# Two gate blocks moved behind the last keys and values, and memory attention as two chains, in a kernel of three transformer blocks

**Profiler page.** The page is one execution under the profiler, slowest core; times in us unless marked ns, Lnnn a source line. Parts: engine busy times, 40 slices in busy tenths (PEclk is TensorE's granted clock), DMA queues, the critical chain, the costliest instruction groups (busy, mean ns, idle before and its releaser), DMA issues.

```text
span 3461.8 us, 49439 instructions
## 1 busy us (share of the span) xinstructions
PE 3306.4 (96%) x20586; PEld 2949.8 (85%) x20586; DVE 2147.7 (62%) x2962; ACT 1445.3 (42%) x1846; POOL 181.1 (5%) x268
## 2 busy tenths in 40 slices
PE   7999999999999999999999898999969999999998
PEld 7988887778789999999999678886647999999786
DVE  6778767766656565555665556565465666666444
ACT  5433444445433333333333355442344444444343
POOL 1100000111000000000000000000000000000000
PEclk9999999999999999999999899999989999999999
DMA  7777765777767777776777466654216566666765
GB/s 272 250 239 248 225 182 177 242 265 235 224 188 238 216 216 222 219 225 210 217 225 218 153 199 190 173 155 115 80 43 206 155 183 184 184 184 183 227 193 158
DMA packets 412673, 685.29 MB, mean 198 GB/s; under 512 B 29424, under 2 KB 192240, under 8 KB 411680
## 3 DMA queue, kind: packets, MB, share of 16 engines
q1 hardware_dynamic: 377216, 551.90, 51.7%
q0 software_dynamic: 35232, 130.22, 12.3%
HBM read 671.52 MB, written 10.50 MB: 197 GB/s over the span
## 4 chain that ended last, share of the span: by engine, by line
PE 89%; DVE 5%; ACT 3%; issue 1%; DMA 1%; POOL 0%; ACTq 0%; DVEq 0%; POOLq 0%
PE lin L531 15%; PE lin L533 14%; PE lin L532 14%; PE lin L522 13%; PE lin L523 12%; PE lin L524 12%; DVE wlo L1433 1%; PE psS L689 1%; ACT whi L916 1%; PE psS L667 1%; PE psS L484 1%; PE psM L553 1%; PE psT L678 1%; PE psS L773 1%; PE psS L602 0%
## 5 line engine op out<-in xcount | busy, mean ns | idle before, releaser
L1433 DVE TENSOR_TENSOR wlo<-raw,whi 128x1024 fp32r<-128x1024 f32 (+2 forms) x1056 | 1279.5, 1213 | 1117.2 <-ACT whi L916 1114.5
L916 ACT ACTIVATE whi<-raw 128x1024 fp32r<-128x1024 f32 (+2 forms) x1056 | 1107.4, 1050 | 1574.3 <-PE lin L533 924.6
L522 PE MATMUL lin<-h2hi,whi 128*128 128x256 f32 x1408 | 399.7, 284 | 3.1 <-DVE h2lo L1454 3.1
L523 PE MATMUL lin<-h2lo,whi 128*128 128x256 f32 x1408 | 399.0, 283 | 0.0
L524 PE MATMUL lin<-h2hi,wlo 128*128 128x256 f32 x1408 | 399.0, 283 | 0.0
L522 PEld LDWEIGHTS lin<-h2hi,whi 128*128 128x128 f32 x1408 | 271.0, 192 | 3.5 <-DVE h2lo L1454 3.5
L523 PEld LDWEIGHTS lin<-h2lo,whi 128*128 128x128 f32 x1408 | 271.0, 192 | 0.0
L524 PEld LDWEIGHTS lin<-h2hi,wlo 128*128 128x128 f32 x1408 | 270.9, 192 | 0.0
L1522 DVE SCALAR_TENSOR_TENSOR acc_x<-raw_ada,csil,acc_x 128x512 f32<-128x512 f32 x360 | 268.2, 745 | 0.0
L522 PE MATMUL lin<-hbhi,whi 128*128 128x256 f32 x896 | 259.9, 290 | 3.0 <-DVE hklo L1465 3.0
L531 PE MATMUL lin<-whi,hahi 128*128 128x512 f32 x640 | 257.2, 402 | 4.6 <-DVE halo L1461 4.1
(11 more groups left out here) (463 smaller groups left out, 6674.1 us busy)
## 6 DMA issues: line engine op xcount, KB each, us to landing
raw_ada<-in_w_ada POOLq DMA_DIRECT2D x192, 512.0 KB, 5.1
raw<-in_w_kv SPq DMA_DIRECT2D x384, 256.0 KB, 3.1
raw<-in_w_up SPq DMA_DIRECT2D x176, 512.0 KB, 3.7
raw<-in_w_in_a SPq DMA_DIRECT2D x128, 512.0 KB, 4.2
raw<-in_w_in_b SPq DMA_DIRECT2D x96, 512.0 KB, 4.4
raw<-in_w_in SPq DMA_DIRECT2D x88, 512.0 KB, 3.8
raw<-in_w_down SPq DMA_DIRECT2D x88, 512.0 KB, 4.2
raw<-in_w_mem_kv SPq DMA_DIRECT2D x64, 512.0 KB, 4.7
```

The costliest lines, as they stand in the source:

```text
L522: nc.tensor.matmul(out, wh, xhi[:, k, :], start=begins, stop=False)
L523: nc.tensor.matmul(out, wh, xlo[:, k, :], start=False, stop=False)
L916: return nc.scalar.activation(out, in_, ACT.Copy)
L1433: nc.vector.tensor_tensor(wlo[:, j, 0:n], raw[:, u % RAW_SLOTS, 0:n], whi[:, j, 0:n].bitcast(F32), ALU.subtract).then_inc(*split.mark(u))
```

**Old kernel.**

| what | value |
|---|---|
| runs, median (three) | 3460.55 us |
| profiled execution | 3463.13 us |
| its span, first to last instruction | 3461.8 us |
| granted TensorE clock, mean | 0.979 |
| TensorE busy | 3306.4 us (96%) |
| VectorE busy | 2147.7 us (62%) |
| ScalarE busy | 1445.3 us (42%) |
| DMA, mean | 198 GB/s |

**Task.**

```python
for gi, (window, dil) in enumerate(DIL_CONFIG):        # three groups
    o, lse = dilated_group(q, kv[2*gi], kv[2*gi+1], dil, window // dil)
alpha = softmax(stack(lses)); o = sum(alpha[..., None] * stack(outs))
o_dil = o.reshape(B, S, DIL_W) * silu(gate_d)          # 16 heads of 128
o_mem = memory_branch(mq, gate_m, mem_n, w_mem_kv)     # 4 heads of 256
return x + concatenate([o_dil, o_mem], -1) @ w_out
```

**Change tried.** Four edits go together.

Two of the six blocks of `gates_b`, those of heads 8 to 15, become a job of their own, `late_b`, behind the last pair's keys and values. The attention of the last pair of heads is its side work, at two steps per unit, and so are the first two of the twelve turns of the mixture. Heads 8 to 15 write their output without the gate; a late block's gate goes to a buffer of its own, and VectorE multiplies it into the mixture once the four heads are done. The turned mixture gets another place, so that its first eight chunks lie where the keys' and values' input was and the rest where the queries' and gates' input was, which is needed until `late_b` ends (`Chunks`, `room_after`).

Memory attention of both layers becomes two chains, one for each token tile, each with buffers of its own and one PSUM bank for scores, transposes and output. `abreast` advances them in turn. In layer A two side steps of a chain lie between its sections, in layer B one; as the chains take turns, a chain's next section comes two units later in both. In layer B they begin behind 8 units of `gates_b`, which has 32 now.

```diff
-        ("gates_b", ..., blocks_of(4 * D + MEMW, MEMW) + blocks_of(3 * D, D)),
+        ("gates_b", ..., blocks_of(4 * D + MEMW, MEMW) + blocks_of(3 * D, MEMW)),
...
+        ("late_b", t["w_in_b"][0], KD, blocks_of(3 * D + MEMW, MEMW)),
         ("out_b", t["w_out_b"][0], KM, blocks_of(0, D)),
...
+        room_after = {("mix_b", 0): f"kv_b{DH - 2}", ("mix_b", 4): "late_b"}
...
+        def abreast(lane, parts, at_once):
+            lines = [[part] for part in parts]
+            while any(lines):
+                for first in range(0, len(lines), at_once):
+                    for line in lines[first:first + at_once]:
+                        yield from lane.advance(line)
+                    yield PAUSE
...
+        def pe_memory(tag, tt, gap):
...
+            for h in range(MH):
...
+                if h:
+                    yield from pe.wait_ge(mem_d, (tag, h - 1, tt, "out"))
+                for c in range(2):
+                    ins = nc.tensor.matmul(bank[:, 0:S], mqT[...], mkT[...], start=(c == 0), stop=(c == 1))
+                yield from pauses(gap)
+                yield from pe.wait_ge(mem_a, (tag, h, tt, "exp"))
+                for c in range(2):
+                    ins = nc.tensor.transpose(bank[:, S + c * P:S + (c + 1) * P], p_sb[...], ident[:, :])
+                yield from pauses(gap)
+                yield from pe.wait_ge(mem_d, (tag, h, tt, "turned"))
+                for c in range(2):
+                    ins = nc.tensor.matmul(bank[:, 0:MDH], pT_sb[...], mv[...], start=(c == 0), stop=(c == 1))
+                yield from pauses(gap)
...
-                yield from pe_memory_a()
+                yield from abreast(pe, [pe_memory("a", tt, 2) for tt in range(NT)], 1)
+                yield from pauses(2)
...
+            def memory_b():
+                yield from pauses(8)
+                yield from abreast(pe, [pe_memory("b", tt, 1) for tt in range(NT)], 1)
+                yield PAUSE
...
+            def first_mix():
+                yield from pe.wait_ge(dil_d, (DH - 1, 1, "out"))
+                for n in range(2):
+                    yield from pe_turn("mix_b", n)
+                    yield PAUSE
+            pe.side.append(first_mix())
+            yield from pe_linear("late_b", (hbhi, hblo), "hb", rate=2)
             yield from pe.drain(pe.side)
-            yield from pe.wait_ge(dil_d, (DH - 1, 1, "out"))
...
-            yield from pe_linear("out_b", (bhi, blo), "mix_b", True)
+            yield from pe_linear("out_b", (bhi, blo), "mix_b", True, begun=2)
...
+        def act_finish_late_b(block):
+            yield from act.wait_ge(lin, block.units[-1])
+            if block.number:
+                yield from act.wait_ge(gated, (0, 1))
+            for tt in range(NT):
+                ins = nc.scalar.activation(gate_b[:, tt, :], lin_bank[block.bank][tt][:, :], ACT.Sigmoid)
...
+        def dve_finish_late_b(block):
...
+            yield PAUSE
+            for tt in range(NT):
+                yield from dve.wait_ge(taken_a, (block.job, b) if tt else (block.job, b, 0))
+                ins = nc.vector.tensor_tensor(gate_b[:, tt, :], lin_bank[block.bank][tt][:, :], gate_b[:, tt, :], ALU.mult)
...
+            yield from dve.wait_ge(dil_d, (DH // 2 + 4 * b + 3, 1, "out"))
+            for tt in range(NT):
+                yield from dve.wait_ge(taken_d, (block.job, b) if tt else (block.job, b, 0))
+                nc.vector.tensor_tensor(mix_b[:, tt, c], mix_b[:, tt, c], gate_b[:, tt, :], ALU.mult)
...
+                    if h < DH // 2:
+                        ins = nc.vector.scalar_tensor_tensor(out=dst, in0=psS[:, 0, 0:P], ..., in1=dst, op0=ALU.mult, op1=ALU.mult)
+                    else:
+                        ins = nc.vector.tensor_scalar(dst, psS[:, 0, 0:P], stat((*key, "1/sum")), None, ALU.mult)
```

More of the change, by code:

```diff
@@ L76, in also, with __init__, __getitem__ @@
         self.at[event] = self.value
+class Chunks:
+    def __init__(self, *tiles):
+        self.tiles = tiles
+    def __getitem__(self, index):
+        rows, chunk, columns = index
+        first = chunk.start if isinstance(chunk, slice) else chunk
+        for tile in self.tiles:
+            n = tile.shape[1]
+            if first < n:
+                if isinstance(chunk, slice):
+                    return tile[rows, first:first + chunk.stop - chunk.start, columns]
+                return tile[rows, first, columns]
+            first -= n
+            chunk = slice(chunk.start - n, chunk.stop - n) if isinstance(chunk, slice) else chunk - n
+        raise IndexError(index)
 class Lane:
@@ L464, in pe_rows_ready @@
             elif name == "mix_b":
[L465 removed]
+                if c < DH // 2:
+                    yield from pe.wait_ge(dil_d, (c + 1, 1, "out"))
+                elif c < DH:
+                    yield from pe.wait_ge(gated, (c // 4 - 2, 1))
+                else:
+                    yield from pe.wait_ge(mem_d, ("b", n - RH, 1, "out"))
             elif name == "mix_c":
@@ L589, in pe_retention @@
             yield PAUSE
[L591 to L621, removed]
@@ L665, in pe_dilated @@
                         yield from pe.wait_ge(dil_d, (h, 0, "out") if tt else (h - 1, 1, "out"))
+                    else:
+                        for n in range(NT):
+                            yield from pe.wait_ge(mem_d, ("b", MH - 1, n, "out"))
                     for g in range(NG):
@@ L1358, in act_program, with first_mix @@
                 act.side.append(act_dilated(h))
+            def first_mix():
+                yield PAUSE
+                for n in range(2):
+                    yield from act_pair("mix_b", n)
+                    yield PAUSE
+            act.side.append(first_mix())
+            yield from act_linear("late_b", act_finish_late_b, rate=2)
             yield from act.drain(act.side)
+            yield from act.drain(act.post)
             def ctx_norm():
@@ new lines, in dve_memory @@
+                yield from pauses(gap)
+                yield from dve.wait_ge(mem_a, (tag, h, tt, "exp"))
+                nc.vector.reciprocal(stat((*key, "1/sum")), stat((*key, "sum"))).then_inc(*mem_d.mark((tag, h, tt, "inverse")))
+                yield from dve.wait_ge(mem_p, (tag, h, tt, "turned"))
+                nc.vector.tensor_copy(pT_sb[:, :], bank[:, S:2 * S]).then_inc(*mem_d.mark((tag, h, tt, "turned")))
+                yield from pauses(gap)
+                while (job, first + h // 2) not in taken_d.at:
+                    yield PAUSE
@@ new lines, in dve_memory @@
+                yield from dve.wait_ge(taken_d, (job, first + h // 2))
+                yield from dve.wait_ge(mem_p, (tag, h, tt, "out"))
+                yield from dve.wait_ge(mem_d, (tag, h, tt, "inverse"))
+                dst = mix[:, tt, 2 * MEMW + h * MDH:2 * MEMW + (h + 1) * MDH]
+                nc.vector.scalar_tensor_tensor(out=dst, in0=bank[:, 0:MDH], scalar=stat((*key, "1/sum")), in1=dst, op0=ALU.mult, op1=ALU.mult
+                                               ).then_inc(*mem_d.mark((tag, h, tt, "out")))
@@ L2073, in dve_program, with first_mix @@
                 dve.side.append(dve_dilated(h))
+            def first_mix():
+                yield PAUSE
+                for n in range(2):
+                    yield from dve_pair("mix_b", n)
+                    yield PAUSE
+            dve.side.append(first_mix())
+            yield from dve_linear("late_b", dve_finish_late_b, rate=2)
             yield from dve.drain(dve.side)
+            yield from dve.drain(dve.post)
             def ctx_norm():
```

165 lines of the change are left out of this document (82 added, 83 removed).

**Estimate beforehand.** TensorE was taken to bound the kernel, so other engines matter only where it waits. Savings 19.4 + 9.4 + 8.5 = 37.3 us took the profiled 3463.13 to 3425.8, as run median 3423; range 3412 to 3440.

**Effect.** The kernel now needs 1.4% less time.

Four runs after the change have a median of 3415.61 us (3411.43 to 3416.43), four of the kernel before on the same chip 3460.94 us (3457.47 to 3464.13): a ratio of 0.9863, 95% interval 0.9848 to 0.9878. That is 45.3 us faster, 7.4 us under the forecast of 3423 and inside its range. The profiled executions stand 3463.13 - 3416.43 = 46.7 us apart; against this the 37.3 us of the forecast are measured.

The account below looks back on a forecast made before the run.

Parts of the forecast that it names:

- the three stretches named: Memory attention of layer A, the bare end of layer B's gates (12.81 us), the last pair's bare 35.89 us.
- Late gate blocks, forecast 19.4 us: Moving 16 gate units behind the last keys and values covers the last pair's bare 35.89 us; 19.4 us saved.
- The pair's own work: Late stage: TensorE's work for the last pair beside linear units, 9.0 us, ends 7.7 and 10.2.
- the new waits at the double rate: Late stage: TensorE waits because the pair advances twice per unit; 5.0 us, ends 0 and 13.93.
- 1.0 was put for its start: Start of layer B's output projection: table load, sigmoids and multiplies delay unit 2's split; 1.0 us, ends 0 and 4.
- Memory attention of layer B, forecast 9.4: Gates of layer B: two chains started behind 8 units leave no section bare; 9.4 us saved.
- the 1.0 us taken for new waits: Layer B's memory attention: new waits between sections of one chain, two units apart; 1.0 us, ends 0 and 4.
- Memory attention of layer A, forecast 8.5: Two chains with two units between sections cut 10.5 us of TensorE waits to 2.0; 8.5 us saved.
- The late stage does not hide the pair badly: Denies a rival: late-stage waits reach 13.93 us, 8.9 us less saved, 3432 us; chance 0.12.
- The chains do shorten the waits: Denies a rival: waits come from VectorE's queue, layer A saves nothing, B only its bare part; about 3434 us, chance 0.07.
- The clock does not fall: Denies a rival: interruptions halve the clock in the late stage, 16 units take twice 43.5 us; 3467 us, chance 0.03.
- No section is left bare: Denies a rival: step counts wrong, sections run bare at the end of both stages; 3438 us, chance 0.04.

Follow-up runs that it names:

- the second experiment: Kernel before with only the two gate blocks moved late and the last pair covered; both layers keep the single memory chain: 3453.66 us, ratio 0.9969.
- the sixth experiment: Kernel before with three useless 128x128 matmuls after each step of the last pair's drain: 3453.48 us, ratio 0.9975.
- first experiment: Kernel before with only the two-chain memory attention; six gate blocks in their old place, last pair drained bare: 3439.24 us, ratio 0.9929.

**Why the prediction was right, and where its terms were off.**

*What bounds the kernel.* Right. Nearly all that was won lies in the three stretches named and next to them.

*Late gate blocks, forecast 19.4 us.* The term came out at 19.6, 0.1 of it in block 0 of `out_b`, but parts of it were off and cancelled. The pair's own work was put at 9.0, with ends 7.7 and 10.2. The stage's 59.90 less 43.5 for its units, 2.7 of waits and 1.0 for two turned pairs leaves 12.7. Of this, 1.0 is not the pair's: two column sums of the modulation lie in the late stage, which the forecast left out. In the kernel before they lay in the first block of queries. The first row is a group of the late stage after (busy us, mean ns), the second the timeline of TensorE before (start, us):

```profile
L592 PE MATMUL psM<-acc_x,ones 128*1 128x512 f32 x2 | 1.0, 592 | 0.0
...
1003.65 1.02 PE L549 MATMUL psM<-acc_x,ones 128*1 128x512 f32 x2
```

So the pair took 11.7, outside these ends. The forecast had it from the difference of a later pair and the first one; in the kernel after the second pair is 10.5 us longer than the first. Why the same attention costs 1.2 more at the double rate no run separates. The busy times of its matmul groups can't settle it, since matmuls overlap: the three groups of linear matmuls in the late stage print 26.4, 25.0 and 25.0 us, 76.4 in a stage of 59.90.

Against this the new waits at the double rate were 2.7 and not 5.0, and block 0 of the output projection is no longer than before, where 1.0 was put for its start and 0.5 for a tenth turned pair. There the step was mis-sized at one place: I had ScalarE load its table behind the late stage's last unit. It loads it ahead, while it waits for that unit:

```profile
1889.37 1.28 ACT L1073 ACT_TABLE_LOAD   x1
1890.96 1.08 ACT L1073 ACTIVATE gate_b<-lin 128x512 f32<-128x512 f32 x2 [0.30 <-PE lin L576]
```

and VectorE has the split of unit 2 done at 1895.21, 4.3 us after the last matmul of that unit ends (1890.92), not 5.8:

```profile
1891.59 1.29 DVE L1697 TENSOR_TENSOR gate_b<-lin,gate_b 128x512 f32<-128x512 f32 x2 [0.31 <-ACT gate_b L1073]
1892.79 1.28 DVE L1704 TENSOR_TENSOR mix_b<-mix_b,gate_b 128x512 f32<-128x512 f32 x2
1893.99 1.22 DVE L1481 TENSOR_TENSOR wlo<-raw,whi 128x1024 fp32r<-128x1024 f32 x1
```

*Memory attention of layer B, forecast 9.4.* 11.9: 10.0 in the gate blocks and 1.9 at the start of the first pair, which I had put at 0.5; 1.0 of the 1.9 are the two column sums that went to the late stage. The price of a covered step was right: (105.60 - 87.04 - 0.7) / 8 = 2.2 us, taken 2.3. The forecast read the single chain as one unit between all sections. In layer B it had two units at two places of three and one from the output to the next scores, and the only wait ahead of the bare part, 1.7 us for the output read the earlier trace rows, stood there; the 1.0 us taken for new waits, 0.7 measured, came close for a wrong reason.

*Memory attention of layer A, forecast 8.5.* 12.5, where 10.5 was the upper end: 0.4 us of waits are left where 2.0 were kept, 1.0 is gained in block 0 of `out_a`, behind a wait of 4.1 us that both kernels have, and about 1.4 in `gates_a` that were no waits. The upper end was wrong in kind: it counted only the time in which TensorE stood still. In the second and the sixth experiment, with the old chain, `gates_a` takes 240.10 and 240.30 us, so 238.70 is no outlier from above; why the 1.4 is gained is not shown. The reading of the stretch was off at one place as well: one unit lay between the sections of a step, but half a unit ahead of the next scores, and there stood the 5.6 us.

*The rivals.* The late stage does not hide the pair badly (2.7 us of waits, not 13.9). The chains do shorten the waits (first experiment). The clock does not fall: 1.00 over the late stage, with 57.24 of 59.90 us busy. The argument against that rival was weaker than it looked: memory attention A stayed at 1.00 in the profile before, but in the two later profiles with the old chain the granted clock fell right behind the same wait of 2.6 us. No section is left bare. The stretch from 508 to 516 us, in the kernel before and in the second experiment (0.79 in the sixth as well):

```profile
508.00:516.00 8.00, 6.83 (x30) 5.36 (x30) 4.68 (x8) 2.57 (x4) 0.56 (x1) 1.00 0.67 193
...
508.00:516.00 8.00, 6.25 (x23) 5.14 (x24) 3.26 (x7) 2.57 (x4) 0.72 (x1) 0.79 0.64 197
```

*What was not seen.* That the two edits need each other: neither had been priced without the other, and moving the blocks alone makes the gate stage of layer B 12.9 us longer (128.5 us, where 159.1 - 43.5 = 115.6 would be left). The excess of 9.4 us over the forecast is 4.0 in layer A, 2.5 in layer B, 0.2 in the late stage (1.5 and 1.2 with the column sums set off), and 2.7 in blocks that were put at nothing, 0.6 of it in stages that the change doesn't touch. That the term of the late gate blocks came out within 0.2 us was luck, since its parts were off by up to 2.7.

**What to carry to other kernels.**

Time in which a chain of small steps runs with no linear work beside it is paid two ways, in waits and in a lower granted clock for the matmuls that are there; a step cost 7.0 us bare and 2.3 covered, so look first for work that can be moved beside it without breaking an order. Where a price is read from the difference of two stages, list first what else lies in each of them: here two column sums of 1.0 us went unseen, and busy times of groups that overlap can't be added to check it. And before a block of work is moved, ask what it was covering where it stood.

**What the runs showed of the hardware.**

That useless matmuls can shorten a stretch: 75 of them took the granted clock from 0.71 to 1.00 and the stretch from 35.89 to 32.27 us. That one and the same wait of 2.6 us in `gates_a` was followed by a granted clock of 1.00 in one profile and of 0.79 over 8 us in two others. And that a table load can run ahead of the wait that its activation stands in: the load began at 1889.37, the sigmoid, which waits for TensorE's last matmul of the block, at 1890.96.
